# Attention outputs computed transposed in a one-core decoder step: two heads into PSUM partitions 0-63 and 64-127, probabilities normalized ahead of their transposition

## The chip, the cores and the metric

The kernel is one program on 1 core of one Trainium2 chip. Times are device microseconds (us) of that core. The kernel before took 2936.05 us (median of 3 runs, 2935.62 to 2936.62). Five engines work on it: TensorE (PE in the profile; its weight loads are PEld), VectorE (DVE), ScalarE (ACT), GpSimd (POOL) and SyncE (SP, which issues DMAs). Each takes its instructions strictly in order; semaphores tie them together.

## The reference, cut to what matters

The whole step is one layer of a decoder for a prompt of 512 positions and 8 sample tokens: RMSNorm, one combined input projection (q, k, v, indexer, pooling and gate columns), sparse attention, a pooling mixer, gated merge, and a feed-forward part. The change touches only the prompt's attention, 16 heads of 64 columns, queries in blocks of 128:

```python
def attend_selected(q, k_sel, v_sel, valid):
    s = jnp.einsum('bthd,btkhd->bthk', q, k_sel) * (HEAD_DIM ** -0.5)
    s = jnp.where(valid[:, :, None, :], s, -jnp.inf)
    p = jax.nn.softmax(s, axis=-1)
    o = jnp.einsum('bthk,btkhd->bthd', p, v_sel)
    return o
...
    ya = jnp.einsum('btc,cd->btd', attn_o.reshape(b, t, ATTN_WIDTH), w_attn_out)
```

The kernel does not gather: it adds a bias of 0 or -1e30 for each query and key (`blk_bias[i]`, from the indexer's top 128) to dense causal scores. The product with `w_attn_out` wants attention outputs with channels on partitions and positions along the free axis; that is the tensor `attnT`.

## The kernel before, in words

Stages in order of time: norm and transposition of x, pooling and indexer columns of the input projection, the q, k, v columns with the prompt's attention beside them (382 to 877 us), the sample's attention beside gate columns, merge, output projection, feed-forward. All projections run on PE as `unit`s (line 1793 on): a unit is one set of 128 output columns, 16 contraction steps `k`, and in each step three products (high x high, high x low, low x high parts) times two halves of the positions, 6 matmuls of 128 x 260 (line 1811). Weights come from HBM as `raw`; ACT writes their rounded high part `hi` (line 731), POOL the remainder `lo` = raw - hi (line 1100, one instruction of 128 x 2048 for a unit).

The q, k, v stage is a loop of `QKV_IT` = 4 passes. A pass makes four heads: units q0, q1, k0, k1, v0, v1, g0, g1 (the last two are gate columns), where index `jj` 0 or 1 is a pair of heads in the 128 partitions of a tile. The order of everything around the units is written out by `qkv_timeline()` (line 509): each event has a time in slots, one slot being one contraction step of a unit, so unit `n` covers slots 16n to 16n+15. All engines walk the same sorted list and take from it what is theirs. PE puts an event into the slot it falls into, behind that slot's 6 matmuls (`hooks`, line 2029). The attention of a pass is 16 steps `a` (`STEPS`: pair `jj`, query block `i`, head `hh` of the pair; width 128(i+1) keys), a step every 2.8 slots from slot 77.3:

- `score` (t): PE, 3 matmuls over 64 partitions (line 1821) into bank 0 or 1 of `AB`; then DVE (line 1471) adds the bias, writes `pr` and its maximum.
- `exp` (t+1.5): ACT (line 863) writes the exponentials over `pr`, and their row sums to `rs`.
- `turn` (t+4.9): PE transposes the probabilities (line 2004, i+1 transpositions, bank 2); DVE takes 1/sum (`rinv`, line 1478) and copies the bank to `pT` (line 1479).
- `pv` (t+8.2 or 9.1): PE multiplies, probabilities stationary and values moving (line 2011, i+1 matmuls, 64 output columns, bank 3); DVE multiplies the result by `rinv` into `on` (line 1484).
- `oT` (t+10, once for both heads): PE transposes `on` (line 2017, bank 3), DVE copies it to `attnT` (line 1489).

Bank 3 also takes the transposed k and v tiles (`knat` and `vnat`, at slots 50, 66, 82, 98; lines 1985, 1991), which DVE copies out (line 1464) and ACT stores by DMA. PE may write bank 3 only when DVE has taken what was in it (`a3_turn`). DVE also drains the q, k, v units (lines 1446 to 1451) and runs rounds of the sample's top-k (slots 16 to 64). Of every matmul on float32 data (lines 2011, 1896) the trace shows two load and matmul pairs, "passes" here; of one on rounded data, and of a transposition, it shows one.

Of the kernel before, what the change touches and what calls it, by code (L numbers as in the profile page):

```python
# [91 lines left out]
def program(nc, x_prompt, x_sample, cache_k, cache_v, cache_kidx, state_pool, page_table, norm_mix_g, w_in,  # L92
# [5 lines left out]
    def sem(name):  # L98
        return ctx.enter_context(nc.semaphore(name))
# [8 lines left out]
    def at(name, shape, dt, off):  # L108
        return nc.alloc_sbuf_tensor_at(name, shape, dt, offset=base + off)
# [74 lines left out]
    vn = at("vn", [P, 2, 4, P], F32, R2C + 15360)  # L184
    pr = at("pr", [P, 2, SEQ], F32, R2C + 19456)
    pT = at("pT", [P, 2, SEQ], F32, R2C + 23552)
    on = at("on", [P, 4, P], F32, R2C + 27648)
    kn = at("kn", [P, 4, P], F32, R2C + 29696)
    kv = at("kv", [P, 4, AW], F32, R2C)
    qb = at("qb", [P, 2, AW], F32, R2C + 16384)  # L190
# [163 lines left out]
    s_sc = sem("scores_ready")  # L354
    s_mx = sem("scores_maximum_ready")
    s_ex = sem("probabilities_ready")
    s_pt = sem("probabilities_transposed")
    s_ptd = sem("probabilities_drained")
    s_a3 = sem("bank3_written")
# [149 lines left out]
    def qkv_timeline():  # L509

        ev = []
        for n, name in enumerate(["q0", "q1", "k0", "k1", "v0", "v1", "g0", "g1"]):
            for s in range(16):
                ev.append((16 * n + s, "unit", (n, s)))
            ev.append((16 * n + 16.5, "drain", (n, name)))
        for x in range(TOP_PER):
            ev.append((16.6 + 16 * (x // 2) + 0.1 * (x % 2), "top", x))
        for jj in range(2):
            ev.append((16 * (3 + jj) + 2.2, "knat", jj))
            ev.append((16 * (5 + jj) + 2.2, "vnat", jj))  # L520
        for a in range(16):
            t = 77 + 2.8 * a + 0.3
            ev.append((t, "score", a))
            ev.append((t + 1.5, "exp", a))
            ev.append((t + 4.9, "turn", a))
            ev.append((t + (8.2 if STEPS[a][2] else 9.1), "pv", a))
            if STEPS[a][2] == 1:
                ev.append((t + 10.0, "oT", a))
        return sorted(ev, key=lambda e: e[0])


# [10 lines left out]
    DR_E = DR_D + D_PAIRS  # L542

    TIMELINE = qkv_timeline()
    A3_SEQ = [(k, x) for _, k, x in TIMELINE if k in ("knat", "vnat", "pv", "oT")]
    A3_AT = {e: n for n, e in enumerate(A3_SEQ)}
    A3_PER = len(A3_SEQ)

# [711 lines left out]
    def _(dve):  # L1260
# [174 lines left out]
        with dve.Fori(0, QKV_IT) as it:  # L1435
            order.enter(it, 16)
            for t, kind, x in TIMELINE:
# [15 lines left out]
                elif kind == "top":  # L1453
                    dve.max(m8[0:NB, :], scS[:, :])
                    dve.drain()
                    dve.max_index(i8[:, :], m8[0:NB, :], scS[:, :])
                    dve.drain()
                    dve.match_replace(scS[:, :], m8[0:NB, :], scS[:, :], TAKEN)  # L1458
                    dve.tensor_copy(idxf[:, bass.ds(it * (8 * TOP_PER) + 8 * x, 8)], i8[:, :])
                    dve.drain()  # L1460
                elif kind in ("knat", "vnat"):
                    dve.wait_ge(s_ko if kind == "knat" else s_vo, it * 32 + 16 * (x + 1))
                    dve.wait_ge(s_a3, it * A3_PER + (A3_AT[(kind, x)] + 1))
                    dve.tensor_copy(kn[:, :, :] if kind == "knat" else vn[:, x, :, :],
                                    AB[:, 3, :].rearrange("p (t d) -> p t d", t=4)).then_inc(s_a3d, 1)
                elif kind == "score":
                    jj, i, hh = STEPS[x]
                    w = P * (i + 1)
                    dve.wait_ge(s_sc, it * 16 + (x + 1))
                    dve.memset(dheld[:, x:x + 1], 0.0)  # L1470
                    dve.tensor_tensor_reduce(out=pr[:, x % 2, 0:w], in0=AB[:, x % 2, 0:w], in1=blk_bias[i],
                                             scale=-(HD ** -0.5), scalar=3e38, op0=ALU.add, op1=ALU.min,
                                             accum_out=nm[:, x % 2:x % 2 + 1]).then_inc(s_mx, 1)
                elif kind == "turn":
                    jj, i, hh = STEPS[x]
                    w = P * (i + 1)
                    dve.wait_ge(s_pt, it * 16 + (x + 1))
                    order.mark(dve.reciprocal(rinv[:, x % 4:x % 4 + 1], rs[:, x % 4:x % 4 + 1]))
                    dve.tensor_copy(pT[:, x % 2, 0:w], AB[:, 2, 0:w]).then_inc(s_ptd, 1)
                elif kind == "pv":  # L1480
                    jj, i, hh = STEPS[x]
                    dve.wait_ge(s_a3, it * A3_PER + (A3_AT[(kind, x)] + 1))
                    dve.wait_ge(s_ptd, it * 16 + (x + 2))
                    dve.tensor_scalar(on[:, i, HD * hh:HD * hh + HD], AB[:, 3, 0:HD], rinv[:, x % 4:x % 4 + 1],
                                      None, ALU.mult).then_inc(s_a3d, 1)
                elif kind == "oT":
                    jj, i, hh = STEPS[x]
                    dve.wait_ge(s_a3, it * A3_PER + (A3_AT[(kind, x)] + 1))
                    dve.tensor_copy(attnT[:, it * 2 + jj, i // 2, P * (i % 2):P * (i % 2) + P], AB[:, 3, 0:P])\
                        .then_inc(s_a3d, 1)  # L1490
# [298 lines left out]
    def _(pe):  # L1789
# [186 lines left out]
        for it in range(0, QKV_IT):  # L1976
# [3 lines left out]
            def side(kind, x):  # L1980
# [12 lines left out]
                elif kind == "score":  # L1993
                    jj, i, hh = STEPS[x]
                    pe.wait_ge(s_mx, it * 16 + max(x, 1))
                    r = HD * hh
                    split_product(AB[:, x % 2, 0:P * (i + 1)], lambda t: t[r:r + HD, jj, P * i:P * i + P], (qh, ql),
                                  lambda t: t[r:r + HD, jj, 0:P * (i + 1)], (kh, kl)).then_inc(s_sc, 1)
                elif kind == "turn":
                    jj, i, hh = STEPS[x]  # L2000
                    pe.wait_ge(s_ex, it * 16 + (x + 1))
                    pe.wait_ge(s_ptd, it * 16 + (x + 1))
                    for t in range(i + 1):
                        mm = pe.transpose(AB[:, 2, P * t:P * t + P], pr[:, x % 2, P * t:P * t + P], ident[:, :])  # L2004
                    mm.then_inc(s_pt, 1)
                elif kind == "pv":
                    jj, i, hh = STEPS[x]
                    a3_turn(kind, x)
                    pe.wait_ge(s_ptd, it * 16 + (x + 2))
                    for t in range(i + 1):  # L2010
                        mm = pe.matmul(AB[:, 3, 0:HD], pT[:, x % 2, P * t:P * t + P],  # L2011
                                       vn[:, jj, t, HD * hh:HD * hh + HD], start=(t == 0), stop=(t == i))
                    mm.then_inc(s_a3, 1)
                elif kind == "oT":
                    jj, i, hh = STEPS[x]
                    a3_turn(kind, x)
                    pe.transpose(AB[:, 3, 0:P], on[:, i, :], ident[:, :]).then_inc(s_a3, 1)

            events = [(k, x) for _, k, x in TIMELINE if k not in ("drain", "top", "exp")]

            groups, unit_of = {}, None
            for k, x in events:
# [236 lines left out]
```

## Time and profile before

| | |
|---|---|
| median of 3 runs | 2936.05 us |
| the profiled execution's own time | 2935.32 us |
| its span | 2933.6 us |
| mean granted TensorE clock | 0.994 of full |
| PE busy / PEld busy | 97% / 95% |
| DVE / ACT / POOL busy | 49% / 29% / 29% |
| one pass of the q, k, v loop | 123.2 us (507.54 to 630.72 us, the same unit in two passes) |

Busy shares are of the span. A busy PE is not PE at its peak: matmuls are pipelined, and what a matmul costs is read from the starts of two neighbours, not from its duration, which holds the way through the array as well. An entry such as `0.40 PE L1811 ... x2` in the timeline is two matmuls merged; the next entry's start tells when the next one began. Idle time of an engine other than PE costs nothing by itself here.

### The profile page before, as it was taken

How to read it: one execution, taken by the hardware profiler on the slowest of the kernel's cores; microseconds unless marked ns; L12 is line 12 of the kernel's file. 1: busy time of each engine (PE TensorE's matmuls, PEld its weight loads, DVE VectorE, ACT ScalarE, POOL GpSimd, SP SyncE). 2: the span in 40 equal slices, each digit the busy share in tenths (PEclk: the TensorE clock that was granted, in tenths of full speed). 3: DMA queues.
4: the chain of work that ended last, by engine and by line, in shares of the span. 5: the costliest groups of instructions: out<-in, count | busy, mean ns of one | idle time of the engine just before them, and what ended most of it. 6: DMA issues, size and time to landing. Idle time of an engine off the chain costs nothing.

```text
span 2933.6 us, 53028 instructions
## 1 busy us (share of the span) xinstructions
PE 2856.2 (97%) x22735; PEld 2774.2 (95%) x22735; DVE 1425.0 (49%) x2194; ACT 863.7 (29%) x1063; POOL 858.1 (29%) x280
## 2 busy tenths in 40 slices
PE   6999999999999999999989999999999999999997
PEld 6988999999999989999979999999989999999997
DVE  4555863646545404332167777777763223222212
ACT  4133222222222114223343444444432222222212
POOL 2333432332326533433300000000024444444431
PEclk9999999999999999999999999999999999999999
DMA  5222332323227644434424344344363233332321
GB/s 187 98 83 91 99 98 76 98 69 101 69 76 258 201 144 141 130 127 130 127 80 137 117 144 133 120 145 127 126 225 137 87 116 116 116 134 97 116 101 59
DMA packets 268734, 354.75 MB, mean 121 GB/s; under 512 B 9706, under 2 KB 199346, under 8 KB 267225
## 3 DMA queue, kind: packets, MB, share of 16 engines
q1 hardware_dynamic: 232067, 296.01, 30.5%
q10 hardware_dynamic: 29262, 30.28, 3.1%
q0 software_dynamic: 7200, 25.30, 2.5%
q8 instruction: 180, 2.95, 0.4%
q14 instruction: 25, 0.20, 0.0%
HBM read 310.55 MB, written 41.19 MB: 120 GB/s over the span
## 4 chain that ended last, share of the span: by engine, by line
PE 84%; issue 6%; DVE 4%; POOL 2%; ACT 1%; DMA 1%; DVEq 1%; ACTq 0%; POOLq 0%; SPq 0%
PE PP L1811 53%; PE PP L2178 18%; PE AB L2178 3%; PE PP L1835 3%; PE AB L1821 3%; POOL lo L1100 2%; PE AB L2011 1%; PE AB L2069 1%; DVE prod L1523 1%; PE AB L2004 1%; DMA qb<-q_scratch 1%; PE AB L1896 0%; DVE craw L1730 0%; ACT AB L752 0%; DVE scS L1458 0%
## 5 line engine op out<-in xcount | busy, mean ns | idle before, releaser
L1100 POOL TENSOR_TENSOR lo<-raw,hi 128x2048 fp32r<-128x2048 f32 x168 | 798.8, 4755 | 1938.3 <-ACT hi L731 1257.7
L731 ACT ACTIVATE hi<-raw 128x2048 fp32r<-128x2048 f32 x168 | 321.3, 1913 | 627.0 <-PE PP L1811 608.5
L1811 PE MATMUL PP<-zh,hi 128*128 128x260 f32 x2080 | 442.5, 294 | 2.0 <-DVE dheld L1312 1.1
L1811 PE MATMUL PP<-fh,hi 128*128 128x260 f32 x2048 | 413.6, 283 | 7.2 <-issue 5.0
L1811 PE MATMUL PP<-zh,lo 128*128 128x260 f32 x2080 | 419.4, 283 | 0.0
L1811 PE MATMUL PP<-zl,hi 128*128 128x260 f32 x2080 | 419.2, 283 | 0.0
L1811 PE MATMUL PP<-fh,lo 128*128 128x260 f32 x2048 | 413.4, 284 | 0.0
L1811 PE MATMUL PP<-fl,hi 128*128 128x260 f32 x2048 | 412.7, 283 | 0.0
L1622 DVE TENSOR_TENSOR lo<-raw,hi 128x1024 fp32r<-128x1024 f32 x224 | 274.4, 1226 | 158.8 <-ACT hi L991 158.8
L1811 PEld LDWEIGHTS PP<-zh,hi 128*128 128x128 f32 x2080 | 320.6, 189 | 19.4 <-issue 14.7
L1763 DVE TENSOR_TENSOR h<-PP,h 128x520 f32<-128x520 f32 x128 | 89.5, 700 | 500.6 <-PE PP L1811 500.6
L1811 PEld LDWEIGHTS PP<-fh,hi 128*128 128x128 f32 x2048 | 316.2, 189 | 8.1 <-issue 6.4
L1811 PEld LDWEIGHTS PP<-zh,lo 128*128 128x128 f32 x2080 | 321.4, 189 | 0.0
L1811 PEld LDWEIGHTS PP<-zl,hi 128*128 128x128 f32 x2080 | 321.1, 189 | 0.0
L991 ACT ACTIVATE hi<-raw 128x1024 fp32r<-128x1024 f32 x224 | 237.2, 1061 | 279.0 <-DVE raw L1639 75.7
L1811 PEld LDWEIGHTS PP<-fh,lo 128*128 128x128 f32 x2048 | 316.5, 189 | 0.0
L1811 PEld LDWEIGHTS PP<-fl,hi 128*128 128x128 f32 x2048 | 315.5, 189 | 0.0
L742 ACT COPY held<-eps 1x1 f32<-1x1 f32 x113 | 21.3, 189 | 363.9 <-PE PP L1811 253.5
L1811 PE MATMUL PP<-mgh,hi 128*128 128x260 f32 x512 | 104.7, 286 | 0.1
L1811 PE MATMUL PP<-mgh,lo 128*128 128x260 f32 x512 | 103.1, 283 | 0.0
L1811 PE MATMUL PP<-mgl,hi 128*128 128x260 f32 x512 | 103.1, 283 | 0.0
L2178 PE MATMUL PP<-a,hi 128*128 128x260 f32 x512 | 95.3, 286 | 5.8 <-DVE stg L1692 5.8
(387 smaller groups left out, 5406.0 us busy)
## 6 DMA issues: line engine op xcount, KB each, us to landing
raw<-in_w_in_dram SPq DMA_DIRECT2D x36, 2048.0 KB, 9.0
raw<-in_w_up_dram SPq DMA_DIRECT2D x32, 2048.0 KB, 9.0
raw<-in_w_down_dram SPq DMA_DIRECT2D x32, 2048.0 KB, 8.0
ffn_scratch<-stg SPq DMA_DIRECT2D x32, 520.0 KB, 2.8
craw<-ffn_scratch SPq DMA_DIRECT2D x16, 1040.0 KB, 6.5
raw<-in_w_out_dram SPq DMA_DIRECT2D x8, 2048.0 KB, 9.7
gates_scratch<-gst ACTq DMA_DIRECT2D x32, 260.0 KB, 3.5
raw<-in_w_attn_out_dram SPq DMA_DIRECT2D x8, 1024.0 KB, 5.4
```

Source lines behind the costliest of these rows:

```text
L731: act.activation(part(hi, kind, u), raw_unit(kind, u), ACT.Copy).then_inc(hi_done, 1)
L991: act.activation(ring_hi[i % 4], up_weights(s, pos), ACT.Copy).then_inc(up_hi, 1)
L1100: pool.tensor_tensor(part(lo, kind, u), raw_unit(kind, u), part(hi, kind, u).bitcast(F32), ALU.subtract)\
L1523: dve.tensor_tensor(prod[:, :], kv[:, g % 4, :], qb[:, b % 2, :], ALU.mult).then_inc(s_kvu, 1)
L1622: dve.tensor_tensor(ring_lo[i % 4], up_weights(s, pos), ring_hi[i % 4].bitcast(F32), ALU.subtract)\
L1763: dve.tensor_tensor(hm, PP[:, e, :, 0:HC], hm, ALU.add).then_inc(drained[e], 1)
L1811: mm = pe.matmul(PP[:, slot, f, 0:HC], w[:, k, P * e:P * e + P], a[:, f, :], start=(k == 0 and n == 0), stop=(k == nk - 1 and n == 2))
L1821: mm = pe.matmul(out, sta(stas[a]), mov(movs[b]), start=(n == 0), stop=(n == 2))
L1835: mm = pe.matmul(PP[:, u % 2, 0, 0:QI_N], w[:, k, :], a, start=(k == 0 and n == 0), stop=(k == KD - 1 and n == 2))
L2004: mm = pe.transpose(AB[:, 2, P * t:P * t + P], pr[:, x % 2, P * t:P * t + P], ident[:, :])
L2011: mm = pe.matmul(AB[:, 3, 0:HD], pT[:, x % 2, P * t:P * t + P], vn[:, jj, t, HD * hh:HD * hh + HD], start=(t == 0), stop=(t == i))
L2178: mm = pe.matmul(out, w[:, k, :], a, start=(k == 0 and n == 0 and not onto), stop=(k == KH - 1 and n == 2), skip_group_check=onto or opens)
```

## The change

The factor 1/sum is applied to the probabilities `pr` in SBUF before they are transposed: a new event `norm` (t+3.4) on DVE, between `exp` and `turn`, makes the reciprocal, waits for it, and multiplies 128 x 128(i+1) elements in place. `turn` on PE now waits for that (`s_nrm`). `pv` happens once for both heads, at t+6.9 of the second head's step: values stationary (128 x 64), transposed probabilities moving (128 columns), the first head's output to partitions 0-63 of bank 3 and the second head's to 64-127, key block by key block in turn. The result is `attnT`'s tile as it stands; the event `oT`, the tensor `on` and the multiplication behind `pv` are gone. The counts of bank 3 (`A3_SEQ`) follow.

```diff
--- before.py
+++ after.py
@@ -184,7 +184,6 @@
     vn = at("vn", [P, 2, 4, P], F32, R2C + 15360)
     pr = at("pr", [P, 2, SEQ], F32, R2C + 19456)
     pT = at("pT", [P, 2, SEQ], F32, R2C + 23552)
-    on = at("on", [P, 4, P], F32, R2C + 27648)
     kn = at("kn", [P, 4, P], F32, R2C + 29696)
     kv = at("kv", [P, 4, AW], F32, R2C)
     qb = at("qb", [P, 2, AW], F32, R2C + 16384)
@@ -354,6 +353,7 @@
     s_sc = sem("scores_ready")
     s_mx = sem("scores_maximum_ready")
     s_ex = sem("probabilities_ready")
+    s_nrm = sem("probabilities_normalized")
     s_pt = sem("probabilities_transposed")
     s_ptd = sem("probabilities_drained")
     s_a3 = sem("bank3_written")
@@ -522,10 +522,10 @@
             t = 77 + 2.8 * a + 0.3
             ev.append((t, "score", a))
             ev.append((t + 1.5, "exp", a))
+            ev.append((t + 3.4, "norm", a))
             ev.append((t + 4.9, "turn", a))
-            ev.append((t + (8.2 if STEPS[a][2] else 9.1), "pv", a))
             if STEPS[a][2] == 1:
-                ev.append((t + 10.0, "oT", a))
+                ev.append((t + 6.9, "pv", a))
         return sorted(ev, key=lambda e: e[0])
 
 
@@ -542,7 +542,7 @@
     DR_E = DR_D + D_PAIRS
 
     TIMELINE = qkv_timeline()
-    A3_SEQ = [(k, x) for _, k, x in TIMELINE if k in ("knat", "vnat", "pv", "oT")]
+    A3_SEQ = [(k, x) for _, k, x in TIMELINE if k in ("knat", "vnat", "pv")]
     A3_AT = {e: n for n, e in enumerate(A3_SEQ)}
     A3_PER = len(A3_SEQ)
 
@@ -1471,19 +1471,19 @@
                     dve.tensor_tensor_reduce(out=pr[:, x % 2, 0:w], in0=AB[:, x % 2, 0:w], in1=blk_bias[i],
                                              scale=-(HD ** -0.5), scalar=3e38, op0=ALU.add, op1=ALU.min,
                                              accum_out=nm[:, x % 2:x % 2 + 1]).then_inc(s_mx, 1)
+                elif kind == "norm":
+                    jj, i, hh = STEPS[x]
+                    w = P * (i + 1)
+                    dve.wait_ge(s_ex, it * 16 + (x + 1))
+                    then(dve.reciprocal(rinv[:, x % 4:x % 4 + 1], rs[:, x % 4:x % 4 + 1]))
+                    dve.tensor_scalar(pr[:, x % 2, 0:w], pr[:, x % 2, 0:w], rinv[:, x % 4:x % 4 + 1], None, ALU.mult)\
+                        .then_inc(s_nrm, 1)
                 elif kind == "turn":
                     jj, i, hh = STEPS[x]
                     w = P * (i + 1)
                     dve.wait_ge(s_pt, it * 16 + (x + 1))
-                    order.mark(dve.reciprocal(rinv[:, x % 4:x % 4 + 1], rs[:, x % 4:x % 4 + 1]))
                     dve.tensor_copy(pT[:, x % 2, 0:w], AB[:, 2, 0:w]).then_inc(s_ptd, 1)
                 elif kind == "pv":
-                    jj, i, hh = STEPS[x]
-                    dve.wait_ge(s_a3, it * A3_PER + (A3_AT[(kind, x)] + 1))
-                    dve.wait_ge(s_ptd, it * 16 + (x + 2))
-                    dve.tensor_scalar(on[:, i, HD * hh:HD * hh + HD], AB[:, 3, 0:HD], rinv[:, x % 4:x % 4 + 1],
-                                      None, ALU.mult).then_inc(s_a3d, 1)
-                elif kind == "oT":
                     jj, i, hh = STEPS[x]
                     dve.wait_ge(s_a3, it * A3_PER + (A3_AT[(kind, x)] + 1))
                     dve.tensor_copy(attnT[:, it * 2 + jj, i // 2, P * (i % 2):P * (i % 2) + P], AB[:, 3, 0:P])\
@@ -1998,7 +1998,7 @@
                                   lambda t: t[r:r + HD, jj, 0:P * (i + 1)], (kh, kl)).then_inc(s_sc, 1)
                 elif kind == "turn":
                     jj, i, hh = STEPS[x]
-                    pe.wait_ge(s_ex, it * 16 + (x + 1))
+                    pe.wait_ge(s_nrm, it * 16 + (x + 1))
                     pe.wait_ge(s_ptd, it * 16 + (x + 1))
                     for t in range(i + 1):
                         mm = pe.transpose(AB[:, 2, P * t:P * t + P], pr[:, x % 2, P * t:P * t + P], ident[:, :])
@@ -2008,15 +2008,13 @@
                     a3_turn(kind, x)
                     pe.wait_ge(s_ptd, it * 16 + (x + 2))
                     for t in range(i + 1):
-                        mm = pe.matmul(AB[:, 3, 0:HD], pT[:, x % 2, P * t:P * t + P],
-                                       vn[:, jj, t, HD * hh:HD * hh + HD], start=(t == 0), stop=(t == i))
+                        for head in range(2):
+                            rows = slice(HD * head, HD * head + HD)
+                            mm = pe.matmul(AB[rows, 3, 0:P], vn[:, jj, t, rows], pT[:, head, P * t:P * t + P],
+                                           start=(t == 0), stop=(t == i))
                     mm.then_inc(s_a3, 1)
-                elif kind == "oT":
-                    jj, i, hh = STEPS[x]
-                    a3_turn(kind, x)
-                    pe.transpose(AB[:, 3, 0:P], on[:, i, :], ident[:, :]).then_inc(s_a3, 1)
-
-            events = [(k, x) for _, k, x in TIMELINE if k not in ("drain", "top", "exp")]
+
+            events = [(k, x) for _, k, x in TIMELINE if k not in ("drain", "top", "exp", "norm")]
 
             groups, unit_of = {}, None
             for k, x in events:
```

By these times the events on PE fall into slots as follows (before: pv 0 in slot 86, pv 1 in 88, oT 1 in 90, and so on to pv 15 and oT 15 in 127): pv 1 in 87 (ahead of turn 2), pv 3 in 92, pv 5 in 98 (right behind the transpositions of `vnat` 1), pv 7 in 103, pv 9 in 109, pv 11 in 115 (ahead of turn 12), pv 13 in 120, pv 15 in 126. Scores and turns stay in their slots. On DVE `norm` a stands behind the score of step a+1 and ahead of turn a; `norm` 0 also stands behind the drain of unit v0, `norm` 6 behind that of v1 and ahead of the copy of `vnat` 1.

## Rows read from the trace of the kernel before

**Rows 1.** Busy time by window: start:end, length, then per engine busy us; clock granted.

```profile
440.00:508.00 68.00, 67.53 (x511) 61.96 (x510) 28.92 (x117) 17.43 (x40) 13.72 (x3) 1.00 0.25 80
```

**Rows 2.** A group by line and form: busy us, mean ns of one | idle before.

```profile
L2011 PE MATMUL AB<-vn,pT 128*128 128x64 f32 x320 | 43.9, 268 | 0.0
```

**Rows 3.** Timeline of PE (start us, us, what), around one pv and one oT.

```profile
452.04 0.40 PE L1811 MATMUL PP<-zh,lo 128*128 128x260 f32 x2
...
452.75 0.41 PE L1811 MATMUL PP<-zl,hi 128*128 128x260 f32 x2
...
507.21 0.33 PE L2017 MATMUL AB<-ident,on 128*128 128x128 f32 x1 [0.47 <-DVE on L1484]
507.31 0.48 PE L1811 MATMUL PP<-zh,hi 128*128 128x260 f32 x2
```

**Rows 4.** Chain that ended last (start us, us, what): 16 float32 passes of 260 columns.

```profile
89.50 3.51 PE AB L1896 x16
```

**Rows 5.** Timeline of PE around the first score of a pass.

```profile
442.07 0.41 PE L1811 MATMUL PP<-zh,lo 128*128 128x260 f32 x2
...
443.23 0.40 PE L1811 MATMUL PP<-zl,hi 128*128 128x260 f32 x2
```

**Rows 6.** Multiplications SBUF to SBUF on DVE: by line (ns min/median/max), then timelines.

```profile
L1384 DVE TENSOR_SCALAR bias<-rl,wN x3: 355/422/487, 176.1 to 180.5; 128x256 f32<-128x256 f32 x1, 128x384 f32<-128x384 f32 x1, 128x512 f32<-128x512 f32 x1
...
334.83 4.59 POOL L1100 TENSOR_TENSOR lo<-raw,hi 128x2048 fp32r<-128x2048 f32 x1 [7.24 <-ACT hi L731]
...
337.55 2.10 DVE L1406 TENSOR_SCALAR bias<-bias 128x384 f32<-128x384 f32 x1 [0.23 <-issue]
...
990.74 0.17 DVE L1540 RECIPROCAL rinv<-rs 128x1 f32<-128x1 f32 x1 [2.30 <-ACT pS L879]
990.94 0.36 DVE L1541 TENSOR_SCALAR pS<-pS,rinv 128x257 f32<-128x257 f32 x1
```

**Rows 7.** Timelines of DVE, POOL and PE around the end of unit v1 (slots 96 to 99).

```profile
466.43 0.69 DVE L1471 CUSTOM_DVE_ANT_0 pr<-AB,bias 128x512 f32<-128x512 f32 x1
...
468.84 0.69 DVE L1464 COPY vn<-AB 128x512 f32<-128x512 f32 x1 [0.93 <-PE AB L1991]
...
466.58 4.56 POOL L1100 TENSOR_TENSOR lo<-raw,hi 128x2048 fp32r<-128x2048 f32 x1 [15.07 <-ACT hi L731]
...
468.20 0.60 PE L1991 MATMUL AB<-ident,vT 128*128 128x128 f32 x4
```

**Rows 8.** The same around the end of unit v0 (slots 80 to 85).

```profile
446.63 0.16 DVE L1451 COPY vS<-PP 128x8 f32 x1
...
449.11 0.09 DVE L1471 DVE_READ_ACCUMULATOR2_ANT nm<- 128x1 f32 x1
...
446.93 4.59 POOL L1100 TENSOR_TENSOR lo<-raw,hi 128x2048 fp32r<-128x2048 f32 x1 [8.07 <-ACT hi L731]
...
447.69 0.27 PE L2004 MATMUL AB<-ident,pr 128*128 128x128 f32 x1
...
450.71 0.27 PE L2004 MATMUL AB<-ident,pr 128*128 128x128 f32 x1
```

**Rows 9.** The same behind the end of unit g0 (slots 112 to 118).

```profile
489.15 0.08 DVE L1471 DVE_READ_ACCUMULATOR2_ANT nm<- 128x1 f32 x1
...
489.89 4.58 POOL L1100 TENSOR_TENSOR lo<-raw,hi 128x2048 fp32r<-128x2048 f32 x1 [18.74 <-ACT hi L731]
...
494.65 0.49 PE L2004 MATMUL AB<-ident,pr 128*128 128x128 f32 x3
```

**Rows 10.** Timeline of PE behind an idle time in the feed-forward stage, and its window.

```profile
1505.87 0.56 PE L2178 MATMUL PP<-a12h,hi 128*128 128x260 f32 x1 [5.53 <-ACT p1c L1018]
1506.22 0.42 PE L2178 MATMUL PP<-a12l,hi 128*128 128x260 f32 x1
...
1509.90 0.36 PE L2178 MATMUL PP<-a12h,hi 128*128 128x260 f32 x1
...
1500.00:1530.00 30.00, 17.50 (x113) 16.72 (x113) 28.56 (x23) 15.77 (x14) 0.00 (x0) 0.84 0.17 51
```

## The prediction

> **What bounds the kernel now.** I read the page first (the table above): PE is busy 97% of the span and no other engine more than half. The table by windows then shows the stretch in which the change lies: in the 68 us from the first score of a pass to its end PE works 67.53 us and DVE 28.9 [rows 1]. PE is the bound there, its work is one list in order, and nothing later in the program waits for attention outputs, so each us that PE gains or loses in a pass moves the end by one us, four times. Three questions remain: what PE executes less or more, which wait of PE becomes the last, and what the new DVE instruction meets. The timeline by engine answers them.
>
> **The change part by part, in one pass of the loop.**
>
> The oT events. Eight transpositions go. The one at the end of a pass occupies PE for 507.31 - 507.21 = 0.10 us [rows 3]: 0.8 us. It also waited 0.47 us for DVE's scaled output; the seven others came a slot and more behind theirs. The last pv now has nothing behind it: 0.5 us. Together -1.3 us.
>
> The pv passes. There are 320 before, 80 in a pass of the loop [rows 2], and 80 after: half as many groups, each with two heads. Before, a pass is 128 columns of weights and 64 moving columns. The first pv stretches the distance between two neighbours of the unit from two pairs (0.48 us) to 452.75 - 452.04 = 0.71 us, so a pass costs 0.115 us [rows 3]. After, 64 columns are loaded and 128 move. A float32 pass of 260 columns costs 3.51 / 16 = 0.219 us [rows 4], by the column 0.108 us for 128. The 80 passes go from 9.2 to 8.6 us: -0.6 us. The bounds: passes for the two halves of the array might run side by side (0.054 us each, 4.3 us in all, -4.9), or the load might stay the limit (0.115, no gain). The nearest row is a full-height pass of the same data type, so I take 0.108.
>
> Changing the shape of the array. The scores use 64 rows of it, and cost more than their matmuls: from 442.07 to 443.23 us PE gets two pairs (0.48 us) and three matmuls done; at 0.11 us each these leave 0.35 us for going in and out of that shape [rows 5]. The new pv uses 64 columns, 8 times in a pass, never next to a score: +2.8 us. Nothing in the trace shows a half-width product, so the bounds are 0 and 0.45 us an event (0 to +3.6).
>
> The new wait. `turn` waits for `norm`, and `norm` on DVE stands behind the next step's score. Reciprocal to multiplication takes 0.20 us, and 256, 384 and 512 columns multiply in 0.36, 0.42 and 0.49 us [rows 6]. From the score's end on DVE to a usable result is then 0.5 to 0.7 us, and two slots later PE asks for it. Where the score is 512 wide and DVE is late (step 5) the two meet within 0.1 us. So by itself this wait costs near nothing.
>
> What the multiplication meets. It reads and writes SBUF alone, which the instructions it replaces did not (they read PSUM). A multiplication of 384 columns, 0.42 us elsewhere, took 2.10 us from 337.55 to 339.65 us, while a subtraction on POOL ran to 339.42 [rows 6]: DVE stood until POOL was through, and ended 0.23 us behind it. Copies from PSUM in the same situation keep their length: the 512-column copy in the middle of POOL's instruction takes 0.69 us [rows 7]. POOL runs three such instructions of 4.6 us in the attention part of each pass, behind units v0, v1 and g0. I set each `norm` against them.
>
> - End of v1. POOL starts at 466.58; score 7 on DVE ends at 467.1, so `norm` 6 starts its multiplication near 467.3 and is held until 471.14 + 0.25 = 471.4 us [rows 7]. Behind it on DVE stands the copy of `vnat` 1 (0.69 us), done at 472.05. PE meanwhile finishes those transpositions at 467.85: they began at 468.20 and took 0.44 until the next unit matmul could go, but oT 3 (0.10) and the six passes of pv 4 (0.69) that stood ahead are gone. And pv 5 now stands in the same slot, wants bank 3, and waits for that copy. PE stands 472.05 - 467.85 = 4.2 us. The margin by which POOL is first is 0.7 us, and both sides hang on PE's position. +4.2 us.
> - End of v0. The drain's last copy starts at 446.63; with 0.09 us to the next start and 0.20 for the reciprocal, `norm` 0's multiplication starts at 446.92. POOL starts at 446.93 [rows 8]. This is a draw. If DVE is first, POOL ends near 451.8, `norm` 1 (its score ends at 449.2 on DVE) is held instead, to 452.05, and PE, which wants turn 1 from 450.6 on, stands 1.45 us. If POOL is first, turn 0 waits from 447.6 to 451.8: 4.2 us. The Trainium skill ("SBUF — State Buffer", section "SBUF: two separate sides") has DVE and GpSimd take a shared port pair by an exclusive lock, held for the whole instruction, for whichever starts first; by it too this place goes to one or the other and is never shared. POOL's start is the rougher record and its work begins behind it, so I take DVE first: +1.45 us.
> - End of g0. `norm` 12 starts near 489.4 and is done before POOL starts at 489.89. `norm` 13 is held to 494.7, PE wants turn 13 at 494.55 [rows 9]: +0.2 us.
>
> The clock. Behind an idle time of 5.53 us, 18 matmuls of the unit's shape start between 1506.22 and 1509.90, 0.22 us apart, the 1.2 GHz level, where 0.12 [rows 3] is the 2.4 GHz level; the window's granted clock is 0.84 [rows 10]. With the first of them, which took 0.35, that is some 1.9 us lost. In the attention part the clock is 1.00 throughout. An idle time of 4.2 us lies below the one shown; I give it an even chance, +0.95 us, bounds 0 and 1.9.
>
> Sum of a pass: -1.3 - 0.6 + 2.8 + 4.2 + 1.45 + 0.2 + 0.95 = +7.7 us; of four, +31 us. The profiled execution took 2935.3 us (span 2933.6 and 1.7 around it), so 2966 us by its own time; it stands 0.7 us below the median of the runs, which gives 2967 us.
>
> **Rivals.**
>
> *POOL first at the end of v0.* For: the starts are 0.01 us apart, in all four passes alike, so it would decide all four at once. Against: only POOL's late start within its record. The stall is 4.2 instead of 1.45 us and has its own even chance of the low clock (0.95): +3.7 a pass, +15, 2982 us.
>
> *The two halves run side by side.* The two heads' passes alternate by pairs and go to different column halves and partitions; nothing in the code orders one head behind the other. For: each uses half the array. Against: no row shows two float32 passes overlapping, all neighbours in the trace start one after another. It saves 8.6 - 4.3 = 4.3 us a pass, 17 in all: 2950 us. "TensorE: Matmul & The Clock Gate" in the Trainium skill, section "Part 3: Packing small matmuls — row/col tiling", says products with distinct column groups run concurrently; no run here shows it, and its measured cases are not float32.
>
> *The multiplication isn't held.* For: the row that shows holding is a multiplication by constants, not by a column of `rinv`. Against: it is the same kind of instruction on the same memory. Then only the bank remains at the end of v1: the copy starts at 468.1 instead, pv 5 waits 0.9 us. -1.3 - 0.6 + 2.8 + 0.9 = +1.8 a pass, 2943 us.
>
> *Faster than before: the half-width products are free to enter and run side by side.* The place is the eight pv events: -1.3 for oT, -4.9 for passes, nothing for the shape, -6.2 us a pass. It decides from the point where the stalls together are below 6.2 us. By my sum with clock they are 6.8 and the result is +0.6 a pass; if the idle times leave the clock alone (5.85 us) it is -0.35 a pass, and if `norm` isn't held (0.9 us) -5.3 a pass, 2915 us. The events of 64 rows speak against free entry.
>
> **How the numbers follow.** Forecast as summed 0.40; POOL first 0.22; side by side 0.20; not held 0.09; free and side by side 0.09. A difference below 0.2% (6 us) can't be told from none. Faster is most of the last case, 0.08. Same is its rest, where it meets the stalls, and the half of "not held" in which shape or passes come out a little cheaper, with a few of the side by side outcomes: 0.09. Slower is the rest, 0.83. The likeliest case alone spans 2958 (no low clock, entry at half its price) to 2978 (low clock each time, entry at 0.45, norm 13 later). The range takes in the side by side case and its cheaper entry below, and POOL first with the low clock half the time above: 2944 to 2986 us.
>
> **What would show it.** Right: DVE's multiplication lasting over 4 us once a pass in the slots behind v1, and over 2 us once behind v0; PE idle some 4 us ahead of pv 5, put down to DVE's copy of `vn`; about 1.5 us ahead of turn 1 or 4 ahead of turn 0; a pv pass every 0.11 us; an extra 0.1 us and more at both ends of each pv; a loop pass of 131 us instead of 123.2. Wrong: multiplications of 0.3 to 0.5 us all along (not held); pv of four passes within 0.25 us (side by side); the next unit matmul coming 0.12 us behind a pv as behind any other (no price for shape); a loop pass at or below 123 us, which would overturn the forecast's sign.

## The result, and the profile after

The changed kernel takes 2979.61 us (median of 4 runs, 2974.79 to 2980.57) against 2935.84 us (4 runs, 2933.33 to 2936.62) beside it: a ratio of 1.0142, 95% interval 1.0130 to 1.0154. It is slower, as forecast, and 12.6 us above the predicted 2967 us, inside the range. The profiled execution took 2980.57 us, its span is 2978.8 us, and the mean granted clock is 0.985 where it was 0.994.

The waits of PE say first where the time is. Each row of this view of the kernel after has the line that waited, what released it, then the us in all, the number of times, and the longest:

```profile
PE AB L2013 <- DVE vn L1464: 16.1, 4, 4.0
PE AB L2004 <- DVE pr L1479: 16.0, 8, 3.7
```

There are two new waits of about 4 us, once each in a pass: pv 5 behind DVE's copy of `vn`, and a turn behind the new multiplication (line 1479). The eight waits of the second row are four of 3.7 us (turn 0) and four of 0.29 us (turn 13). Below, "behind v0" and "behind v1" mean the slots behind the end of that unit. DVE and POOL in the timeline of the kernel after, to be read against [rows 7] and [rows 8]:

```profile
446.11 0.15 DVE L1478 RECIPROCAL rinv<-rs 128x1 f32<-128x1 f32 x1
446.30 4.61 DVE L1479 TENSOR_SCALAR pr<-pr,rinv 128x128 f32<-128x128 f32 x1
450.83 0.68 DVE L1464 COPY vn<-AB 128x512 f32<-128x512 f32 x1
...
452.96 0.29 DVE L1479 TENSOR_SCALAR pr<-pr,rinv 128x128 f32<-128x128 f32 x1
...
473.10 4.33 DVE L1479 TENSOR_SCALAR pr<-pr,rinv 128x512 f32<-128x512 f32 x1
477.35 0.68 DVE L1464 COPY vn<-AB 128x512 f32<-128x512 f32 x1
...
504.41 1.01 DVE L1479 TENSOR_SCALAR pr<-pr,rinv 128x384 f32<-128x384 f32 x1
...
446.33 4.50 POOL L1100 TENSOR_TENSOR lo<-raw,hi 128x2048 fp32r<-128x2048 f32 x1 [8.07 <-ACT hi L731]
472.62 4.52 POOL L1100 TENSOR_TENSOR lo<-raw,hi 128x2048 fp32r<-128x2048 f32 x1 [21.79 <-ACT hi L731]
```

128 columns take 0.29 us alone and 4.61 us beside POOL's instruction; the two long ones end 0.1 and 0.3 us behind POOL's. POOL's own lasts no longer than before (4.50 and 4.52 us, 4.6 before). PE behind these two, from the same view (a row of line 1811 with `x2` is a pair of unit matmuls; the next pair starts 0.24 us later at full clock):

```profile
450.97 0.47 PE L2004 MATMUL AB<-ident,pr 128*128 128x128 f32 x1 [3.71 <-DVE pr L1479]
...
453.34 0.64 PE L1811 MATMUL PP<-zh,lo 128*128 128x260 f32 x2
453.77 0.64 PE L1811 MATMUL PP<-zh,hi 128*128 128x260 f32 x2
...
457.64 0.51 PE L1811 MATMUL PP<-zh,hi 128*128 128x260 f32 x2
...
478.08 1.55 PE L2013 MATMUL AB<-pT,vn 128*64 128x128 f32 x12 [4.02 <-DVE vn L1464]
479.56 0.80 PE L1811 MATMUL PP<-zh,hi 128*128 128x260 f32 x2
...
482.25 0.51 PE L1811 MATMUL PP<-zh,hi 128*128 128x260 f32 x2
...
486.43 1.09 PE L2013 MATMUL AB<-pT,vn 128*64 128x128 f32 x16
487.46 0.51 PE L1811 MATMUL PP<-zh,hi 128*128 128x260 f32 x2
```

Behind each idle time pairs of unit matmuls start 0.43 us apart instead of 0.24 (453.34 to 453.77): this is the 1.2 GHz level. The windows of the kernel after say the same in their granted clock (columns as in [rows 1]; the clock is the last but two):

```profile
451.00:458.00 7.00, 7.00 (x29) 6.03 (x30) 2.10 (x10) 0.60 (x2) 0.00 (x0) 0.53 0.13 40
458.00:473.00 15.00, 15.00 (x109) 12.48 (x108) 7.66 (x31) 4.63 (x9) 0.38 (x1) 1.00 0.00 1
...
478.00:482.00 4.00, 3.92 (x24) 3.42 (x25) 0.44 (x3) 0.81 (x2) 0.00 (x0) 0.57 0.89 278
482.00:512.00 30.00, 29.71 (x229) 25.52 (x229) 14.36 (x55) 7.71 (x19) 4.58 (x1) 1.00 0.15 52
...
718.00:724.00 6.00, 6.00 (x26) 5.23 (x26) 1.36 (x8) 0.60 (x2) 0.00 (x0) 0.50 0.15 44
```

The last row is from the third pass. Windows of 0.2 us show how long the low level lasts: behind v0 some 10 us in the third pass and some 7 us in the other three, behind v1 some 10 us in the third pass and some 3.5 us in the other three. From POOL's subtraction behind v0 to the same one in the next pass the times are 132.92, 133.03 and 136.95 us, where the kernel before has 123.20, 123.18 and 123.15.

### The profile page after: what moved, and what is told of

It reads as the page before. It is cut to its first block, busy times and chain, and to the rows that moved or that the text cites. A ratio compares the mean times of both kernels' runs of the same rounds, so it can differ in the third digit from the quotient of the medians.

```text
span 2978.8 us, 52868 instructions
## 1 busy us (share of the span) xinstructions
PE 2870.4 (96%) x22703; PEld 2772.4 (93%) x22703; DVE 1467.8 (49%) x2194; ACT 863.9 (29%) x1063; POOL 859.1 (29%) x280
## 4 chain that ended last, share of the span: by engine, by line
PE 81%; issue 6%; DVE 6%; POOL 2%; DVEq 1%; ACT 1%; DMA 1%; ACTq 0%; POOLq 0%; SPq 0%
PE PP L1811 52%; PE PP L2176 17%; PE AB L2176 3%; PE PP L1835 3%; PE AB L1821 2%; POOL lo L1100 2%; PE AB L2013 1%; PE AB L2004 1%; DVE pr L1479 1%; PE AB L2067 1%; DVE scS L1458 1%; DVEq L1457 1%; DVE m L1454 1%; DVE prod L1523 1%; DMA qb<-q_scratch 1%
## 5 line engine op out<-in xcount | busy, mean ns | idle before, releaser
L863 ACT ACTIVATE pr<-pr,nm 128x128 f32<-128x128 f32 (+3 forms) x64 | 35.9, 561 | 238.3 <-DVE nm L1471 214.3
```

The lines of the kernel that those rows point to most:

```text
L863: act.activation(pr[:, x % 2, 0:P * (i + 1)], pr[:, x % 2, 0:P * (i + 1)], ACT.Exp, scale=-1.0, bias=nm[:, x % 2:x % 2 + 1], accum_out=rs[ ...
```

## The experiments

Each is timed against the kernel before on the same chip, and a ratio is to that kernel's time beside it; it had medians of 2937.66, 2937.73 and 2937.52 us beside the three groups, which are 1 to 4, 5 to 8 and 9 to 11. Intervals in brackets are of 95%. The theory: the loss is the multiplication held by POOL's subtraction, the idle time of PE behind it, and the low clock behind that. Rivals: the new shape of pv, or the normalization's mere place in the chain.

**1. No multiplication** (a second reciprocal stands in its place, so the attention outputs are not normalized).

```diff
-                    dve.tensor_scalar(pr[:, x % 2, 0:w], pr[:, x % 2, 0:w], rinv[:, x % 4:x % 4 + 1], None, ALU.mult)\
-                        .then_inc(s_nrm, 1)
+                    dve.reciprocal(rinv[:, x % 4:x % 4 + 1], rs[:, x % 4:x % 4 + 1]).then_inc(s_nrm, 1)
```

> The changed kernel with the multiplication of the probabilities by 1/sum left out (so attention outputs are not normalized); the reciprocal, the norm event and its semaphore stay, a second reciprocal of one column takes the multiplication's place. Theory 'held': VectorE's multiplication waits for GpSimd's subtraction, PE waits behind it twice a pass of the loop (3.7 and 4.0 us) and then runs at the low clock for some 6 and 3.6 us. Without it there remains a wait of about 0.9 us for bank 3 in slot 98. A pass goes from 133.0 to about 121.3 us, the whole to about 2928 us. Rival 'late chain': PE waits because norm stands behind the next score on VectorE, whatever it executes; then the reciprocals alone keep most of the waits and the time stays above 2965 us.

Measured 2928.83 us, 0.9969 of before (0.9957 to 0.9982), a pass of 120.9 us. Without the multiplication the whole loss is gone, and the transposed pv by itself gains.

**2. The multiplication on ScalarE**, at the same time in the list.

```diff
+                elif kind == "norm":
+                    jj, i, hh = STEPS[x]
+                    act.wait_ge(s_rcp, it * 16 + (x + 1))
+                    act.activation(pr[:, x % 2, 0:P * (i + 1)], pr[:, x % 2, 0:P * (i + 1)], ACT.Copy,
+                                   scale=rinv[:, x % 4:x % 4 + 1]).then_inc(s_nrm, 1)
...
-                    then(dve.reciprocal(rinv[:, x % 4:x % 4 + 1], rs[:, x % 4:x % 4 + 1]))
-                    dve.tensor_scalar(pr[:, x % 2, 0:w], pr[:, x % 2, 0:w], rinv[:, x % 4:x % 4 + 1], None, ALU.mult)\
-                        .then_inc(s_nrm, 1)
+                    dve.reciprocal(rinv[:, x % 4:x % 4 + 1], rs[:, x % 4:x % 4 + 1]).then_inc(s_rcp, 1)
```

> The same multiplication, put on ScalarE (an activation Copy with the reciprocal as scale); VectorE makes the reciprocal alone. Theory 'held': only VectorE's form collides with GpSimd, so the waits of 3.7 and 4.0 us and the low clock behind them go, a wait of about 0.9 us for bank 3 in slot 98 stays, and one of some tenths may come where ScalarE's weight rounding of 1.9 us stands ahead of norm 12. About 2929 us, below the kernel before by some 7. Rival 'late chain': the chain score, exp, norm, turn gets longer still by a hop between engines, so PE waits at more turns and the time is above 2975 us.

Measured 2929.37 us, 0.9973 (0.9963 to 0.9984), a pass of 121.3 us. The same data at the same place is multiplied and the loss is gone: what matters is the engine and not the length of the chain. A wait of 0.8 us a pass for bank 3 is left, ahead of pv 5.

**3. `norm` 1.1 slots earlier on DVE**, and **4. only `norm` 0 earlier** (the comments say which line belongs to which).

```diff
-            ev.append((t + 3.4, "norm", a))
+            ev.append((t + 2.3, "norm", a))                        # 3
+            ev.append((t + (2.3 if a == 0 else 3.4), "norm", a))   # 4
```

> The changed kernel with all norm events at t+2.3 instead of t+3.4 slots, so that VectorE multiplies ahead of the next score and norm 0 and norm 6 come ahead of GpSimd's subtraction (by my sum 1.3 and 0.3 us ahead). Theory 'held': the same instructions take 0.29 and 0.49 us there, the two waits and the low clock go, a wait of about 0.8 us for bank 3 stays, norm 13 is still held and delays score 14 on VectorE by 2 us with little seen on PE. A pass near 121.5 us, in all about 2930 us. If the 0.3 us of margin at norm 6 does not hold, 2950 us. Rival 'slow form': the multiplication is slow by itself where it reads a fresh reciprocal; then moving it changes nothing of its length and the time stays near 2979 us.

> Only norm 0 at t+2.3, all others as in the changed kernel: takes away the collision at the end of unit v0 alone. Theory: PE gets back 3.7 us of waiting and about 2.9 us of the low clock behind it in each pass, 26 us in all: about 2953 us. If the low clock costs nothing of its own, only 15 us: 2965 us. If both waits have one common cause that this does not touch, 2979 us.

Number 3: 2933.27 us, 0.9985 (0.9975 to 0.9994), a pass of 122.4 us. Multiplications 0 and 6 now go ahead of POOL and take 0.29 and 0.49 us; 1 and 13 are still held, for 2.7 and 2.8 us, and PE waits 0.8 us at turn 1. Number 4: 2962.43 us, 1.0086 (1.0069 to 1.0102), where 2953 was expected; its passes take 127.2, 129.9 and 129.8 us. Its timeline of DVE, POOL and PE behind v0, and its waits:

```profile
572.71 0.29 DVE L1479 TENSOR_SCALAR pr<-pr,rinv 128x128 f32<-128x128 f32 x1
...
576.67 2.36 DVE L1479 TENSOR_SCALAR pr<-pr,rinv 128x128 f32<-128x128 f32 x1
...
574.36 4.58 POOL L1100 TENSOR_TENSOR lo<-raw,hi 128x2048 fp32r<-128x2048 f32 x1 [8.07 <-ACT hi L731]
...
579.08 0.33 PE L2004 MATMUL AB<-ident,pr 128*128 128x128 f32 x1 [0.78 <-DVE pr L1479]
...
PE AB L2013 <- DVE vn L1464: 16.1, 4, 4.0
PE AB L2004 <- DVE pr L1479: 4.2, 8, 0.8
```

Multiplication 0 now goes ahead of POOL, and the next one is held in its stead (576.67, to POOL's end). That costs PE 0.8 us a pass. The rest of the miss is the clock. One idle time of 4.0 us is left, behind v1, and in the last three passes the low level lasts for some 10 us behind it, as here:

```profile
600.40:603.80 3.40, 3.40 (x21) 3.07 (x22) 0.29 (x1) 0.81 (x2) 0.00 (x0) 0.50 0.90 273
603.80:607.20 3.40, 3.40 (x15) 2.95 (x14) 1.55 (x6) 0.49 (x2) 0.00 (x0) 0.50 1.10 377
607.20:610.60 3.40, 3.40 (x19) 3.20 (x17) 0.69 (x1) 0.00 (x0) 0.00 (x0) 0.61 0.12 43
610.60:614.00 3.40, 3.40 (x35) 3.09 (x35) 1.24 (x7) 0.49 (x2) 0.00 (x0) 1.00 0.02 5
```

Against number 3 such a pass is 7.4 us longer, of which 3.2 are idle time (4.0 against 0.8) and so 4.2 the clock: as much as the kernel after loses to it behind two idle times (4.4, below). In the first pass the low level lasts only some 3.5 us behind the same idle time; that pass is 4.7 us longer than number 3's, 1.5 of it the clock. So the price goes by the time spent at the low level, some 0.4 us for each us of it, and not by the number of idle times: the kernel after spends some 7 and 3.5 us there, together the 10 us of number 4.

**5. The kernel before, with only the normalization moved ahead** (pv and oT as they were; the `norm` of the change is added and pv's multiplication becomes a copy).

```diff
+            ev.append((t + 3.4, "norm", a))
...
-                    dve.tensor_scalar(on[:, i, HD * hh:HD * hh + HD], AB[:, 3, 0:HD], rinv[:, x % 4:x % 4 + 1],
-                                      None, ALU.mult).then_inc(s_a3d, 1)
+                    dve.tensor_copy(on[:, i, HD * hh:HD * hh + HD], AB[:, 3, 0:HD]).then_inc(s_a3d, 1)
```

> One part of the change alone: the kernel before (64-column pv for each head, output transposed by oT) with the normalization moved ahead of the transposition of the probabilities (norm on VectorE at t+3.4, turn waits for it, the output is only copied). Theory 'held': norm 0 is held by GpSimd and PE waits 3.7 us and loses 2.9 to the low clock; norm 6 is held, behind it on VectorE stands the copy of pv 4, and PE's transpositions of vnat 1 wait for bank 3 some 3.6 us, with 1.8 us of low clock: 12 us a pass, about 2985 us. Rival 'pv costs it': the new form of pv and its change of array shape are what is slow, the moved normalization alone changes little: 2936 to 2942 us.

Measured 2984.48 us, 1.0158 (1.0142 to 1.0173). The loss comes with this half of the change alone. The waits are of the same kind, 3.7 us before turn 0 and now 3.2 us before the transpositions of `vnat` 1:

```profile
PE AB L2011 <- DVE pr L1481: 14.8, 4, 3.7
PE AB L1998 <- DVE on L1492: 12.8, 4, 3.2
```

**6. Number 2 with one head's passes behind the other's**, to see whether the two run side by side.

```diff
-                    for t in range(i + 1):
-                        for head in range(2):
+                    for head in range(2):
+                        for t in range(i + 1):
```

> As e2 (multiplication on ScalarE), but pv runs all key blocks of the first head and then all of the second, instead of the two heads in turn. Theory 'side by side': passes into different column halves overlap and passes into the same half do not, so a pass of 128 columns costs about 0.055 us in e2 and 0.108 us here; only where the heads change is there overlap. 80 passes a loop pass: +3.6 us each, 14 us in all, 2943 us against e2's 2929. Rival 'short pass': a half-width float32 pass simply costs 0.055 us, in any order; then it equals e2 within 2 us.

Measured 2934.86 us, 0.9990 (0.9980 to 0.9999): 5.5 us above number 2, less than half of the 14 us that side by side had expected, where the short pass had expected none. The two intervals just overlap, so the traces have to decide: a pass is 122.8 us where number 2 has 121.3. The 16 passes of one pv and the next unit matmul, first in number 2, then in number 6:

```profile
476.04 1.09 PE L2017 MATMUL AB<-pT,vn 128*64 128x128 f32 x16
477.06 0.51 PE L1815 MATMUL PP<-zh,hi 128*128 128x260 f32 x2
```

```profile
475.02 1.58 PE L2017 MATMUL AB<-pT,vn 128*64 128x128 f32 x16
476.54 0.51 PE L1815 MATMUL PP<-zh,hi 128*128 128x260 f32 x2
```

1.02 us against 1.52. In number 2 the two heads' passes start in pairs, 0.007 us apart in a pair and 0.109 from pair to pair (476.201, 476.208, 476.310, 476.317). In number 6 the first head's start 0.109 apart, from 475.02; the second head's begin at 475.52, when five of the first head's eight have started, and the next ones run between them. So passes of one half never come closer than 0.109 us, those of the two halves overlap, and even head by head they overlap in part, which is why it cost less than expected. "TensorE: Matmul & The Clock Gate" of the Trainium skill, section "Part 3: Packing small matmuls — row/col tiling", has products on distinct column groups run concurrently; these traces show it for float32, where the section names no data type for its measured cases.

**7. and 8. Numbers 2 and 3 with the transposition of v's tiles a slot earlier.**

```diff
-            ev.append((16 * (5 + jj) + 2.2, "vnat", jj))
+            ev.append((16 * (5 + jj) + 1.2, "vnat", jj))
```

> As e2 (multiplication on ScalarE), with the two vnat events one slot earlier (slots 81 and 97), so that VectorE's copy out of bank 3 has a slot of time before pv 5 wants the bank. Theory: takes away the wait of about 0.9 us in slot 98 of each pass: e2 less 3 to 4 us, about 2925 us, 0.35% below the kernel before. If that wait is not there in e2, no difference from e2; if unit v1's drain on VectorE is late, PE waits as long for it in slot 97 and nothing is gained.

> As e3 (multiplication on VectorE, norm at t+2.3), with the vnat events one slot earlier. Theory: the wait for bank 3 of about 0.8 us a pass goes, e3 less 3 us, about 2926 us. But norm 6 now stands directly ahead of unit v1's drain on VectorE, and the transpositions of vnat 1 in slot 97 need that drain: if this makes PE wait, the gain is given back there and the time equals e3.

Number 7: 2927.58 us, 0.9968 (0.9956 to 0.9980), the lowest time of all, below the kernel before and below the change; but its interval overlaps that of number 2, so that the move itself isn't shown to gain. The wait for bank 3 is gone, and one of 0.2 us for the drain of v1, ahead of the transpositions of `vnat` 1, has come in its place. Number 8: 2932.93 us, 0.9985 (0.9976 to 0.9994), where 2926 was hoped for: the same as number 3. Its pass, 122.1 us, is only 0.3 us shorter. Here too the wait for bank 3 is gone and one of 0.2 us for the drain has come.

**9. The multiplication on DVE in the form that also writes out a sum**, and nothing else.

```diff
-                    dve.tensor_scalar(pr[:, x % 2, 0:w], pr[:, x % 2, 0:w], rinv[:, x % 4:x % 4 + 1], None, ALU.mult)\
-                        .then_inc(s_nrm, 1)
+                    dve.tensor_scalar(pr[:, x % 2, 0:w], pr[:, x % 2, 0:w], rinv[:, x % 4:x % 4 + 1], None, ALU.mult,
+                                      ALU.add, accum_out=rinv[:, (x + 2) % 4:(x + 2) % 4 + 1]).then_inc(s_nrm, 1)
```

> The changed kernel, its multiplication on DVE at the same place, but in the form that also writes out the sum over the row (accum_out, which nothing uses). The Trainium skill ("SBUF - State Buffer", the section on which instructions contend) says that this form of a multiplication by a column takes no shared port, where the plain one does. By that, no multiplication is held: 512 columns in some 0.6 us with 0.1 for the sum's output, no idle time on PE above 0.3 us, a pass of 121.5 us, 2930 us. Rival: any DVE instruction that reads and writes SBUF waits for POOL's: two of 4.3 to 4.6 us in a pass as before, 2980 us.

Measured 2929.50 us, 0.9970 (0.9958 to 0.9981), a pass of 121.1 us. The expectation had no idle time above 0.3 us; the wait of 0.8 us for bank 3 is there, as in numbers 1 and 2. Its timeline:

```profile
448.50 0.35 DVE L1479 TENSOR_SCALAR_CACHE_REDUCE pr<-pr,rinv 128x128 f32<-128x128 f32 x1
448.77 0.08 DVE L1479 DVE_READ_ACCUMULATOR pr<-pr,rinv 128x1 f32 x1
...
468.66 0.75 DVE L1479 TENSOR_SCALAR_CACHE_REDUCE pr<-pr,rinv 128x512 f32<-128x512 f32 x1
...
448.54 4.58 POOL L1100 TENSOR_TENSOR lo<-raw,hi 128x2048 fp32r<-128x2048 f32 x1 [8.07 <-ACT hi L731]
468.06 4.56 POOL L1100 TENSOR_TENSOR lo<-raw,hi 128x2048 fp32r<-128x2048 f32 x1 [14.95 <-ACT hi L731]
...
449.29 0.27 PE L2004 MATMUL AB<-ident,pr 128*128 128x128 f32 x1
453.06 0.51 PE L1811 MATMUL PP<-zh,hi 128*128 128x260 f32 x2
...
470.39 0.88 PE L2013 MATMUL AB<-pT,vn 128*64 128x128 f32 x12 [0.79 <-DVE vn L1464]
471.20 0.51 PE L1811 MATMUL PP<-zh,hi 128*128 128x260 f32 x2
471.55 0.40 PE L1811 MATMUL PP<-zl,hi 128*128 128x260 f32 x2
...
473.03 0.51 PE L1811 MATMUL PP<-zh,hi 128*128 128x260 f32 x2
```

The engine, the operands and the place are the same, in the middle of POOL's instruction, and 512 columns take 0.75 us instead of 4.33. That is slower than the plain form alone (0.49), but it is as long away from POOL's instruction (0.75 at 498.89) and never held. So the rival that any DVE instruction between two places in SBUF waits for POOL is out. "SBUF — State Buffer" of the Trainium skill, section "Who interferes with whom", excepts exactly this form; the trace agrees.

**10. POOL's subtraction in the q, k, v loop in four parts**, with the plain multiplication.

```diff
...
+            for c in range(4):
+                r = slice(4 * c, 4 * c + 4)
+                mm = pool.tensor_tensor(part(lo, kind, u)[:, r], raw_unit(kind, u)[:, r],
+                                        part(hi, kind, u)[:, r].bitcast(F32), ALU.subtract)
+            mm.then_inc(lo_done, 1)
```

> The changed kernel, but POOL's subtraction of 128 x 2048 in the q, k, v loop is four of 128 x 512, each about 1.15 us by start. If the multiplication waits for the end of the one POOL instruction that runs, it is held at most some 1.2 us: PE's idle times fall from 3.7 and 4.0 us to below 0.8, too short for the low clock; a pass of 122 to 123 us, 2935 us. Rival: POOL keeps the memory from one instruction to the next without letting DVE in: nothing changes, 2980 us.

Measured 2930.27 us, 0.9974 (0.9964 to 0.9983), a pass of 121.6 us. The timeline of DVE behind v0 (two rows) and v1, and of POOL behind v0:

```profile
449.05 1.07 DVE L1486 TENSOR_SCALAR pr<-pr,rinv 128x128 f32<-128x128 f32 x1
...
451.63 0.96 DVE L1486 TENSOR_SCALAR pr<-pr,rinv 128x128 f32<-128x128 f32 x1
...
469.47 1.10 DVE L1486 TENSOR_SCALAR pr<-pr,rinv 128x512 f32<-128x512 f32 x1
...
448.76 5.00 POOL L1106 TENSOR_TENSOR lo<-raw,hi 128x512 fp32r<-128x512 f32 x4 [7.32 <-ACT hi L731]
```

Each multiplication is held to the end of one part, some 1.25 us long, and then let in: the first one ends at 450.12, where POOL's first part ends at 450.04 and its last at 453.76. The hold lasts one instruction of POOL, even where the next one follows at once. PE waits at most 0.8 us, and the clock stays up (0.994 over the span).

**11. Number 9 with `vnat` a slot earlier**, the edits of 9 and 7.

> The first of these three with the transposition of v's tiles one slot earlier, so that bank 3 is copied out before the pv that wants it. It takes the rest of the wait ahead of that pv (0.7 us a pass at most): 2927 to 2930 us, the same as with the multiplication on ScalarE and this move (2927.6). If DVE's longer queue costs PE something elsewhere, 2932 us.

Measured 2930.43 us (2926.56 to 2931.37), 0.9967 (0.9955 to 0.9980). The wait for bank 3 is gone, a wait of 0.2 us for the drain of v1 has come, and the pass is 0.3 us shorter (120.8), but the times can't be told from number 9's.

## Why the prediction was right in its sign and low in its number

Its steps, in us a pass, are in the table. The clock's price is read from number 9, whose PE does the same work at full clock: turn 0 to the unit behind the second score 453.06 - 449.29 = 3.77 where the kernel after takes 457.64 - 450.97 = 6.67, and pv 5 to the same place 473.03 - 470.39 = 2.64 against 482.25 - 478.08 = 4.17. Together 4.4.

| step | predicted | measured |
|---|---|---|
| oT | -1.3 | some -1.0 (eight at 0.07, and the wait of 0.47) |
| pv passes | -0.6 | -4.8 |
| shape of the array (what a pv costs beyond its passes) | +2.8 | +2.8 |
| end of v1 | +4.2 | +4.0 |
| end of v0 | +1.45 | +3.7 |
| end of g0 | +0.2 | +0.3 |
| clock | +0.95 | +4.4, in the third pass some 4 more |
| sum | +7.7 | +9.4; the pass is 9.8 longer |

Number 9 checks the upper part by itself: -1.0 - 4.8 + 2.8 and its wait of 0.8 make -2.2 a pass, and its pass is 2.1 us shorter than that of the kernel before.

**Right: the hold.** The end of v1 came out as worked: the place, the chain (multiplication, copy of `vn`, pv 5) and the size. Numbers 1, 2, 5, 9 and 10 show the cause from five sides.

**Wrong: who is first behind v0.** The step "POOL's start is the rougher record and its work begins behind it, so I take DVE first" failed. The rival "POOL first at the end of v0" came true. DVE's record starts 0.03 us ahead of POOL's here, 0.01, 0.01 and 0.04 in the other passes, and DVE is held all the same. So a record that starts first by this little doesn't tell which engine gets in first. The price of 3.7 was 0.5 below the rival's 4.2.

**Wrong: the clock.** The step was an even chance of 1.9 us, taken from [rows 10] behind 5.53 us of idle time, and for one idle time in a pass. Here the low level came behind both idle times in every pass and lasted some 3.5, 7 or 10 us, of which somewhat under half is lost. This is the stall that was priced furthest too low, by 3.5 us a pass, and by more in the third pass.

**Wrong: the passes.** The rival "the two halves run side by side" holds too. One pv of 4 passes takes 0.37 us (455.06 - 454.69 in number 9), of 12 0.81, of 16 1.03 (487.46 - 486.43 in the kernel after): 0.055 us a pass, 0.15 fixed. The 80 passes cost 4.4 instead of 9.2. "The nearest row is a full-height pass" was the wrong choice between the two bounds; the lower one held, 4.2 us a pass below the forecast. The sign that the prediction names for it, a pv of four passes within 0.25 us, did not appear: the fixed 0.15 hides it, and only the differences between pvs of 4, 12 and 16 passes show it.

**Right: the shape.** The fixed 0.15 and the wider gaps to both neighbours (in number 9, 454.36 to 454.69 and 471.20 to 471.55, 0.09 and 0.11 more than 0.24) make 0.35 an event, the size worked out from the scores. No run separates a change of the array's shape from anything else that starting such a group may cost, so the size is shown and its reason is not. Rows on both sides of number 9's pv:

```profile
454.36 0.40 PE L1811 MATMUL PP<-zh,lo 128*128 128x260 f32 x2
454.69 0.44 PE L2013 MATMUL AB<-pT,vn 128*64 128x128 f32 x4
455.06 0.44 PE L2004 MATMUL AB<-ident,pr 128*128 128x128 f32 x2
```

So two stall terms too low by 5.7 a pass met one gain too low by 4.2, and the forecast stood only 12.6 us off. That nearness is partly luck. The last rival, "free and side by side", failed as stated, because the entries cost. And yet the transposed pv without the held multiplication is faster than the kernel before by 0.3% (number 9), because the shorter passes and the missing oT give back more than the entries cost. Of the difference between the two profiled executions, 45.25 us, the table accounts for 4 x 9.4 + 4 = 41.6; some 3.7 us are not assigned. Between the spans of the kernel after and number 9 there are 51.2 us, of which the idle times (7.2 a pass, 29 in all) and the clock (4 x 4.4 + 4 = 21.6) leave 0.6 open.

What stays open: why the low level lasts some 3.5 us behind one idle time and some 10 behind another of the same length. The idle time of 3.7 us behind v0 was followed by some 3.5 us of it in three passes of number 5, by some 10 in the third pass of the kernel after and by some 7 in its other three. No experiment here separates it. Nor does any show what inside the chip makes DVE wait for POOL: they show which form waits, for how long, and on what.

## What to carry to other kernels

Ask of every instruction put on DVE which form it has and what POOL runs at that time: a multiplication between two places in SBUF that takes 0.3 to 0.5 us alone lasted as long as POOL's instruction, 4.6 us. ScalarE, a form with a sum, or POOL's work in shorter instructions each took the loss away (2929.4, 2929.5 and 2930.3 us against 2979.6). Where PE is the bound and idle for some 4 us, count the clock behind it as well, up to as much again. Moving one event out of the way can move the next one in (number 4), so a form that isn't held is safer than a better moment.

## What the runs showed of the hardware

- Two float32 products with 64 columns each in the two halves of the array overlap: pairs of passes of 128 moving columns start 0.109 us apart, 0.007 us within a pair, so 0.055 us a pass (numbers 2 and 9). Issued half after half they still overlap in part (number 6: 1.52 us for 16 passes, 1.02 in turn).
- A group of such passes costs 0.35 us beyond its passes (number 9), as much as a group of the scores with 64 rows.
- DVE's multiplication by a column was held to POOL's end even where its record starts 0.01 to 0.04 us earlier; with the accumulator's output 512 columns took 0.75 us beside POOL and away from it.
- POOL's instruction of 128 x 2048 didn't grow while DVE was held (4.50 to 4.52 us, 4.55 to 4.59 before). Between two of POOL's shorter instructions DVE got in (number 10), and the one of POOL's that followed behind v1 took 1.45 us instead of 1.28.
- The granted clock was down behind idle times of 3.2, 3.7 and 4.0 us, for some 3.5 to 10 us each, and stayed at 1.00 behind those of 0.8 us. At the low level PE lost some 0.4 us for each us.
